# Down projection with the feed-forward tile stationary and 512 moving columns, the residual added by identity products, and the final norm taken by token rows

**Profile.** One profiled execution on the slowest core, in us unless ns is written; L12 is line 12 of the kernel. 1 busy time (PEld: TensorE's weight loads), 2 busy tenths in 40 slices (PEclk: granted clock), 3 DMA queues, 4 the chain that ended last, 5 costly groups with the idle time before them and its releaser, 6 DMA issues.

```text
span 601.8 us, 10959 instructions; the slowest of 8 cores (593.7 to 601.8 us)
## 1 busy us (share of the span) xinstructions
PE 551.7 (92%) x4318; PEld 532.6 (89%) x4318; DVE 391.5 (65%) x725; ACT 284.7 (47%) x545; POOL 122.6 (20%) x90
## 2 busy tenths in 40 slices
PE   1988899999999899999888899969999999999973
PEld 1988899999999899888777789969999999999972
DVE  3895724334324625766768674777788898889875
ACT  6653343152251564368566667653243434343414
POOL 0432853220220420345425230000000000000002
PEclk9999899999999999999899999969999999999987
DMA  8935202202012001221401153664455665565402
GB/s 234 299 100 162 71 2 71 67 4 71 28 44 89 2 4 40 43 57 37 105 18 22 35 176 80 181 194 118 131 176 176 187 191 183 177 186 186 154 1 70
DMA packets 25411, 62.74 MB, mean 104 GB/s; under 512 B 1808, under 2 KB 13200, under 8 KB 24720
## 3 DMA queue, kind: packets, MB, share of 16 engines
q1 hardware_dynamic: 25360, 62.03, 34.4%
HBM read 56.75 MB, written 1.05 MB: 96 GB/s over the span
## 4 chain that ended last, share of the span: by engine, by line
PE 46%; DVE 27%; issue 8%; ACT 6%; POOL 2%; DVEq 0%; ACTq 0%; POOLq 0%
PE bank L1221 15%; PE bank L1291 14%; DVE cv L1173 7%; PE bank L1373 6%; DVE slot_k_lo L874 5%; DVE slot_v_lo L874 4%; DVE cv L1170 3%; PE bank L1322 2%; PE bank L1363 2%; ACT slot_v_hi L647 2%; PE bank L1364 2%; ACT slot_k_hi L647 2%; POOL x_sq L516 2%; DVE cv L1194 1%; DVE up L1160 1%
## 5 line engine op out<-in xcount | busy, mean ns | idle before, releaser
L1291 PE MATMUL bank<-WV_hi,xT_hi 128*128 128x260 f32 x272 | 79.1, 291 | 3.6 <-POOL WV_lo L507 3.6
L722 ACT ACTIVATE prob<-bank,gate 128x260 f32<-128x260 f32 (+3 forms) x136 | 56.0, 425 | 46.8 <-PE bank L1364 27.1
L1291 PE MATMUL bank<-WV_hi,xT_lo 128*128 128x260 f32 x272 | 77.7, 286 | 0.0
L1291 PE MATMUL bank<-WV_lo,xT_hi 128*128 128x260 f32 x272 | 77.4, 285 | 0.0
L1221 PE MATMUL bank<-xT_hi,WK_hi 128*128 128x256 f32 (+1 forms) x256 | 73.1, 286 | 0.0
L1221 PE MATMUL bank<-xT_lo,WK_hi 128*128 128x256 f32 (+1 forms) x256 | 72.3, 282 | 0.0
L1221 PE MATMUL bank<-xT_hi,WK_lo 128*128 128x256 f32 (+1 forms) x256 | 72.0, 281 | 0.0
L1373 PE MATMUL bank<-prob,V 128*65 128x260 f32 (+3 forms) x272 | 68.9, 337 | 2.2 <-ACT sums L735 2.2
L516 POOL TENSOR_TENSOR x_sq<-x_sq 128x1024 f32<-128x1024 f32 (+5 forms) x24 | 36.3, 1513 | 103.0 <-ACT x_sq L653 101.7
L1291 PEld LDWEIGHTS bank<-WV_hi,xT_hi 128*128 128x128 f32 x272 | 51.9, 191 | 4.0 <-POOL WV_lo L507 3.8
L1221 PE MATMUL bank<-xg_hi,slot_k_hi 128*128 128x260 f32 x176 | 51.5, 293 | 2.4 <-DVE h L1141 2.4
(11 more groups left out here) (209 smaller groups left out, 1714.1 us busy)
## 6 DMA issues: line engine op xcount, KB each, us to landing
raw_late<-in_w_gate SPq DMA_DIRECT2D x21, 512.0 KB, 3.5
raw_late<-in_w_value SPq DMA_DIRECT2D x21, 512.0 KB, 4.9
raw_late<-in_w_down SPq DMA_DIRECT2D x21, 512.0 KB, 3.9
x_raw<-in_xb SPq DMA_DIRECT2D x7, 1024.0 KB, 6.5
K<-K SPq DMA_DIRECT2D x8, 516.0 KB, 4.2
raw_late<-in_w_out SPq DMA_DIRECT2D x5, 512.0 KB, 7.0
raw_first<-in_w_v SPq DMA_DIRECT2D x3, 520.0 KB, 6.4
raw_first<-in_w_q SPq DMA_DIRECT2D x3, 512.0 KB, 11.2
```

The source lines that it names most:

```text
L722: nc.scalar.activation(prob[s % PROBS][:, c0:QN], score_ps[s % 3][:, c0:QN], ACT.Exp, scale=SCALE, bias=gate[:, n, h:h + 1]).then_inc(exp_ ...
L1291: mm = nc.tensor.matmul(v_ps[v % 4][:, 0:VH], xT.part(a)[:, k, f0:f0 + P], WV.part(c)[:, w0:w0 + VH], start=k == 0 and y == 0, stop=k == K ...
```

**Starting point.**

| | us |
|---|---|
| median of 3 runs | 602.36 |
| lowest and highest | 601.67, 602.98 |
| the profiled execution's own time | 603.6 |
| span of its slowest core (core 5) | 601.8 |
| span of its fastest core (core 2) | 593.7 |
| PE busy, core 5 | 551.7 (92%) |
| DVE busy, core 5 | 391.5 (65%) |
| ACT busy, core 5 | 284.7 (47%) |
| POOL busy, core 5 | 122.6 (20%) |

**Reference program.**

```python
    for l in range(DEPTH):
        z = rmsnorm(h, norm1_g[l]) @ w_in[l]
        ...
        h = h + jnp.concatenate([a, p], axis=-1) @ w_out[l]
        up = causal_dwconv(rmsnorm(h, norm2_g[l]) @ w_up[l], conv_w[l], conv_b[l])
        gate, val = up[..., :D_FF], up[..., D_FF:]
        h = h + (jax.nn.silu(gate) * val) @ w_down[l]
    y = rmsnorm(h, normf_g)
    return y[:, N_META:]
```

**Modification.**

1. `down_tile` is turned around: a 128 by 128 block of the hidden tile (128 tokens of one set) is stationary and 512 columns of `w_down` move. A down tile is 12 products of 512 columns in place of 24 of 256, and a bank of `y_ps` now holds 128 tokens by 512 output channels.
2. The residual is no longer added by DVE at the end. 16 products of `h2` tiles (stationary, plain float32) with the identity (moving, 128 columns) put it into `y_ps` before any down tile: 12 of them behind `mix(7)`, 4 behind the first part of gate tile 0.
3. The final norm works on rows of tokens: ACT squares each bank and sums along the row in the same instruction, DVE and ACT make a factor of one column per set, and DVE multiplies a bank by factor and gain in one instruction; one of four quarters is done by ACT (factor) and POOL (gain).
4. The gain arrives as a tile of 128 by 1024 through one more load on SP (512 KB), behind the load of down tile 0; ACT runs a root of one column ahead of the norm; each store is 128 rows of 512 columns.

```diff
@@ SP
+                if i == AT["down", 0]:
+                    sp.dma_start(gf[:, :], i_["gf"]).then_inc(gf_landed, 16)
+            for n, (s, c) in enumerate(((0, 0), (1, 0), (0, 1), (1, 1))):
+                if (s, c) == (0, 1):
+                    sp.wait_ge(y_last_ready, 1)
+                else:
+                    sp.wait_ge(y_ready, 1 + s + c)
+                sp.dma_start(out[s, :, half(c)], y_out[:, s, half(c)]).then_inc(y_stored[n], 16)
@@ POOL
-            for m in range(KT // 2 - 1):
-                pool.wait_ge(sqf_done, m + 1)
-                nc.gpsimd.tensor_tensor(sqf[:, 2 * m, :], sqf[:, 2 * m, :], sqf[:, 2 * m + 1, :], ALU.add) \
-                    .then_inc(sqf_added, 1)
...
+            pool.wait_ge(y_scaled, 1)
+            pool.wait_ge(gf_landed, 16)
+            nc.gpsimd.tensor_tensor(y_out[:, 0, half(1)], y_out[:, 0, half(1)], gf[:, half(1)], ALU.mult) \
+                .then_inc(y_last_ready, 1)
@@ ACT
+            nc.scalar.activation(fe[:, 1, 0:1], ones[:, 0:1], ACT.Sqrt)
+            def square_of(s, c):
+                nc.scalar.activation(y_sq[:, :], y_ps[2 * s + c][:, :], ACT.Square,
+                                     accum_out=y_sum[:, s, c:c + 1]).then_inc(y_squared, 1)
+            def root_of(s):
+                act.wait_ge(y_summed, s + 1)
+                nc.scalar.activation(y_rstd[:, s:s + 1], y_rstd[:, s:s + 1], ACT.Sqrt).then_inc(rootf, 1)
+            for n, (s, c) in enumerate(((0, 0), (0, 1), (1, 0), (1, 1))):
+                if n == 3:
+                    root_of(0)
+                act.wait_ge(y_done, n + 1)
+                if n:
+                    act.wait_ge(y_squared, n)
+                square_of(s, c)
+            act.wait_ge(rstdf, 1)
+            nc.scalar.activation(y_out[:, 0, half(1)], y_ps[1][:, :], ACT.Copy, scale=y_rstd[:, 0:1]).then_inc(y_scaled, 1)
+            root_of(1)
@@ DVE
-            for m in range(KT // 2):
-                dve.wait_ge(y_done, 2 * m + 2)
-                y = own_frames(slice(2 * m, 2 * m + 2))
-                nc.vector.tensor_tensor(y, y_ps[m][:, :].rearrange("p (e s c) -> p e s c", e=2, s=SETS), y, ALU.add) \
-                    .then_inc(y_added, 1)
...
+            def mean_of(s):
+                nc.vector.scalar_tensor_tensor(y_rstd[:, s:s + 1], y_sum[:, s, 0:1], EPS * D, y_sum[:, s, 1:2],
+                                               ALU.add, ALU.add).then_inc(y_added, 1)
+                dve.wait_ge(y_added, s + 1)
+                nc.vector.tensor_scalar(y_rstd[:, s:s + 1], y_rstd[:, s:s + 1], 1.0 / D, None, ALU.mult) \
+                    .then_inc(y_summed, 1)
+            def factor_of(s):
+                dve.wait_ge(rootf, s + 1)
+                nc.vector.reciprocal(y_rstd[:, s:s + 1], y_rstd[:, s:s + 1]).then_inc(rstdf, 1)
+                dve.wait_ge(rstdf, s + 1)
+            def output(s, c):
+                nc.vector.scalar_tensor_tensor(y_out[:, s, half(c)], y_ps[2 * s + c][:, :], y_rstd[:, s:s + 1],
+                                               gf[:, half(c)], ALU.mult, ALU.mult).then_inc(y_ready, 1)
+            dve.wait_ge(gf_landed, 16)
+            dve.wait_ge(y_squared, 2)
+            mean_of(0)
+            factor_of(0)
+            output(0, 0)
+            dve.wait_ge(y_squared, 4)
+            mean_of(1)
+            factor_of(1)
+            output(1, 0)
+            output(1, 1)
@@ PE
-                for m in range(KT):
-                    part = y_ps[m // 2][:, m % 2 * OWN:(m % 2 + 1) * OWN]
-                    for y, (a, b) in enumerate(PASSES):
-
-                        mm = nc.tensor.matmul(part, w.part(a)[:, m * P:(m + 1) * P], hid[j % 2].part(b)[:, :],
...
+                for s in range(SETS):
+                    for c in range(2):
+                        for y, (a, b) in enumerate(PASSES):
+                            mm = nc.tensor.matmul(y_ps[2 * s + c][:, :], hid[j % 2].part(a)[:, s * P:(s + 1) * P],
+                                                  w.part(b)[:, half(c)], start=False, stop=j == FT - 1 and y == 2,
+                                                  skip_group_check=True)
...
+            def residual(m):
+
+                pe.wait_ge(h2_done, m + 1)
+                for s in range(SETS):
+                    c = m % 4 * P
+                    nc.tensor.matmul(y_ps[2 * s + m // 4][:, c:c + P], h2[:, m, s * QS + HALO:(s + 1) * QS],
+                                     ident[:, :], start=m % 4 == 0, stop=False, skip_group_check=True)
...
+            for m in range(KT - 2):
+                residual(m)
             pe.wait_ge(h2_done, KT - 1)
             up_tile(0, 0, range(KT - 1))
-            pe.wait_ge(h2_done, KT)
+            for m in range(KT - 2, KT):
+                residual(m)
             square_sums()
             up_tile(0, 1, range(KT - 1))
```

More of the change, by code:

```diff
@@ L63 @@
 SMALL = {}
-for _name, _n in (("g1", KT), ("g2", KT), ("gf", KT), ("p_scale", GROUPS), ("inv_halo", SETS * GROUPS),
+for _name, _n in (("g1", KT), ("g2", KT), ("p_scale", GROUPS), ("inv_halo", SETS * GROUPS),
                   ("bias", TILES), ("valid", TILES), ("b_f", HEADS), ("conv", 2 * FT * 4)):
@@ L311, in encoder_block @@
             lambda at: (sb("Q1", [P, HEADS, QN], F32R, at), sb("Q2", [P, HEADS, QN], F32R, at)),
-            lambda at: (sb("x_own", [P, KT, QN], F32, at), [pair(f"hid{s}", [P, OWN], at) for s in range(2)]))
+            lambda at: (sb("x_own", [P, KT, QN], F32, at), [pair(f"hid{s}", [P, OWN], at) for s in range(2)],
+                        sb("gf", [P, D], F32, at)))
         top = fe[:, 0, 0:4]
@@ L410, in chunk_cols, with half @@
             return slice(frames(a)[0], sum(frames(b - 1)))
-        def own_frames(k):
-            return h2[:, k, :].rearrange("p k (s c) -> p k s c", s=SETS)[:, :, :, HALO:]
+        def half(c):
+            return slice(c * HALF, (c + 1) * HALF)
         def units_before(b):
@@ L490, in _ @@
                 load_weights(i)
[L491 to L499 removed]
+                if i == AT["down", 0]:
[3 more added lines that the diff above has]
+                    sp.wait_ge(y_last_ready, 1)
+                else:
+                    sp.wait_ge(y_ready, 1 + s + c)
+                sp.dma_start(out[s, :, half(c)], y_out[:, s, half(c)]).then_inc(y_stored[n], 16)
+            for n in range(2 * SETS):
+                sp.wait_ge(y_stored[n], 16)
         @block.gpsimd
@@ L1521, in _ @@
                     up_tile(j, ("gate", "value").index(kind))
-            pe.wait_ge(rstd2, 1)
-            for m in range(0, KT - 2, 2):
-                pe.wait_ge(sqf_added, m // 2 + 1)
-                nc.tensor.matmul(turn_ps[:, 0:OWN], ones[:, :], sqf[:, m, :], start=m == 0, stop=False)
-            pe.wait_ge(sqf_done, KT // 2)
-            for m in (KT - 2, KT - 1):
-                mm = nc.tensor.matmul(turn_ps[:, 0:OWN], ones[:, :], sqf[:, m, :], start=False, stop=m == KT - 1)
-            mm.then_inc(statf_done, 1)
 def host(inputs):
@@ L1600 @@
     ins = {k: nc.dram_tensor("in_" + k, v.shape, F32, kind="ExternalInput").ap() for k, v in cores[0].items()}
-    out = nc.dram_tensor("out", (P, KT, OWN), F32, kind="ExternalOutput").ap()
+    out = nc.dram_tensor("out", (SETS, P, D), F32, kind="ExternalOutput").ap()
     encoder_block(nc, ins, out)
     r = run_bass_kernel_spmd(nc, [{"in_" + k: v for k, v in c.items()} for c in cores], core_ids=list(range(CORES)))
-    rows = [r.results[c]["out"].transpose(2, 1, 0).reshape(SETS, SET, D) for c in range(CORES)]
+    rows = [r.results[c]["out"] for c in range(CORES)]
     return np.concatenate(rows, axis=1).reshape(1, SEQ, D)
```

70 lines of the change are left out of this document (17 added, 53 removed).

**Predicted.** Two loops of 8.58 us (PE; DVE with ACT) bound the steps, DVE's chain and the norm the ends. Steps 0, residual 0, clock -1.2, last tiles 0, norm -5.0: -6.2 us, from 602.36 to 596.1; range 593.8 to 598.9.

**Effect.** Run time went down by 1.0%.

| | before | with the change |
|---|---|---|
| median, same chip | 602.54 (4 runs) | 595.15 (4 runs: 594.51, 594.63, 595.67, 598.51) |
| ratio, 95% interval | | 0.9895 [0.9873, 0.9917] |
| spans of the eight cores | 593.7 to 601.8, mean 598.4 | 591.4 to 596.8, mean 592.4 |

What follows compares the result with a forecast made beforehand.

Steps and rivals of the forecast that it cites:

- Steps at nothing: Down tiles, steps 0 to 18: 12 products of 512 columns at 0.234 us cost the same as 24 of 256.
- the upper end of 0.253: Down tiles in the steps: highest price in us of a 512-column product, costing 4.3 us over 19 steps.
- the slower rival (from 0.259): Down tiles: wide products cost more than two narrow ones, cancelling the gain from 0.259 us a product; chance 0.10.
- Two loops side by side: Feed-forward steps: PE's own work and a ring of DVE and ACT, each 8.58 us, hardly waiting for each other.
- lengthening PE's counts at once: Feed-forward steps: PE has no slack, so longer PE work adds time, a hundredth of a microsecond counting 19 times.
- PE's small waits ahead of down tiles: Feed-forward steps: a sign of being right, with DVE's step still 8.58 us and its wait for ACT 0.76.
- The residual at nothing: Before the steps: 16 identity products at 0.25 us each fit PE's idle times and cost nothing.
- The clock, -1.2: First gate tile: less PE idle time keeps the clock up, shortening DVE's wait; 1.2 us gained, bounds 0 and 2.2.
- The last two down tiles at nothing: After the steps: same columns and same wait for hidden tiles 19 and 20; 0, bounds -0.5 and +0.5 us.
- The norm, -5.0: Last product to end of span: 13.1 us becomes 8.1, gain 5.0, bounds 3.8 and 5.5.
- S + 8.1: Final norm and stores: forecast end of the span, 8.1 us after S, the start of the last product.
- DVE beside POOL in the norm: Final norm: DVE's output with one input in a bank is not blocked by POOL, 0; otherwise about 1.0 us.

Runs made afterwards that it cites:

- e3: The changed kernel with each product of 512 columns cut into two of 256; on cores 4 to 7 spans 590.1 to 591.9 us.
- e2: The changed kernel with the third pass of every down tile left out (8 products instead of 12); 595.19 us.
- e8: The changed kernel with the middle tap of the convolution left out in all steps, cutting DVE's work; 588.5 us, ratio 0.9775.
- e9: The changed kernel with both the third pass of the down tiles and the middle tap of the convolution left out; 570.82 us, ratio 0.9481.
- e1b: The kernel before, with 16 identity products as filler in PE's idle times, residual still added at the end, run again; 601.2 against 602.0 us, ratio 1.000.
- a2: The changed kernel itself, run again on one chip beside the version with all idle times filled; 594.3 us, ratio 0.9877.
- e7: The changed kernel with the load of the gain moved to the end of the weight stream; 595.62 us, ratio 0.9898.

**Why the prediction was right, and where not.**

- **Steps at nothing: right.** The 512-column product takes 0.234, the value taken, and the upper end of 0.253 and the slower rival (from 0.259) did not come. e3 gives DVE the same step with the narrow form.
- **Two loops side by side: right, but not that PE has no slack.** e2, e8 and e9 show the two loops, and that shortening PE's alone does nothing. That "lengthening PE's counts at once" and "a hundredth of a microsecond there counts 19 times" is wrong: in e3 PE's step is 0.04 longer and nothing is later, because PE runs 7 us ahead of DVE and idles 3.3 at the end. So the upper end was priced too high. At 0.253 PE would have fallen back by the 4.3 us of the prediction, of which 3.3 lie in that idle time; by this estimate about 1 would have been left. As the product cost what was taken, the error did not touch the sum. PE's small waits ahead of down tiles, which were to show the mechanism, did not appear either, because its own 8.60 is no shorter than before.
- **The residual at nothing: right, at a smaller price.** 0.22 a product instead of 0.25, in the idle time.
- **The clock, -1.2: right in kind, over-sized.** The stage shrank by 0.4 us on the mean of cores, 0.7 in e1b, 0.9 in a2, 1.1 in e7. The idle time left is 2.43, not 2.0, as a faster residual ends earlier: only two of the last four products are left to do when `h2` tile 7 arrives. Half clock still follows it on some cores. That the first `scale_up` would follow the reciprocal without a wait on most cores held in a2 (six of eight) and e7 (seven), and not in the change's own profile (three). One reading was wrong: the earlier trace rows were taken to show half clock behind a single idle time of 2.2, but on that core it had set in at 397.1, behind the first idle time of 2.35. The long case of 9.8 to 9.9 did not come again where the residual stood at the seam (8.9 at most in every profile that has products there).
- **The last two down tiles at nothing: right.** 4.58 before, 4.68 after, on the mean. How long they take is a matter of clock on each core, and varies with the execution: 5.38 in a2, 4.23 in e7, with the same products.
- **The norm, -5.0: under-sized by 1.0.** This is the term that missed. Its end was put at S + 8.1 and came at S + 7.04 (7.36 on the mean). Two things in it: 0.25 for each narrow step was too much, they take 0.15 to 0.20, so the last store is issued at S + 4.05 instead of 4.4; and from the last issue to the end it is 3.0 instead of the 3.65 carried over from stores of another shape, which landed in 2.4 to 3.1 us where these take 2.1 to 2.5. Against it, one instruction that I did not have: each square with a row sum brings a read of the accumulator of 0.19 us. It is hidden, but the two squares behind each other take 0.78 apiece.
- **DVE beside POOL in the norm: right,** 0.743 to 0.752 for all three outputs.

The total, 595.15 against 596.1, is closer than its terms, and in part by luck: the norm gave 1.0 more, the clock 0.1 to 0.8 less. The chances add up to 0.93 for faster and 0.02 for the same, where 0.92 and 0.03 are written. What stays open is the size of the clock's part in the kernel's time, since the interval of e1b is 1.6 us to each side.

**What to carry to other kernels.**

If an engine is busy all the time and nobody waits for it, look for a second loop of the same length before counting any gain; shorten each alone, then both, and lengthen the busy one a little too, since it may have slack that only the end of the stage shows. A stage in which a pipeline runs empty has its own bound, apart from the repeating step, and must be priced by itself (3.3 us here, which e8 gave back unasked). A norm at the end of a kernel is a chain of latencies: taking it along the axis in which its factor is one column per partition turned a reciprocal of 1.76 us and three engines' round trips into steps of 0.2.

**What the runs showed of the hardware beyond that.**

- ACT's square with a row sum of 512 columns is two instructions: 597 ns, and 194 to 197 ns for the read of the accumulator.
- A product with 512 moving columns of the split operands is issued 0.234 us after the one before, one of 256 columns 0.117 with the weights stationary (before) and 0.1195 with the hidden tile stationary (e3): some 0.005 us a pair is all that the wide form saves. The Trainium skill ("TensorE: Matmul & The Clock Gate", section Back-to-back issue gap) gives 131 ns for a sustained stream of 512 columns, and 518 cycles for one alone. The trace lies near the second (216 ns at 2.4 GHz, measured 234) and not at the first.
- A plain float32 product of 128 by 128 by 128 takes two instructions and 0.22 us.
- An idle time of 2.4 us on PE was followed by half clock on some cores and not on others of the same execution (14 of 48 in six executions), and the same core differed between executions; after 0.6 us it was on none of 16.
